# Mixture-of-experts stage pipelined by one pair of experts, with 2 MB weight units, row-half attention scores and router sums in column quarters

**Profiler page.** One profiled execution on the slowest core, in us unless ns is written; L12 is line 12 of the kernel. 1 busy time (PEld: TensorE's weight loads), 2 busy tenths in 40 slices (PEclk: granted clock), 3 DMA queues, 4 the chain that ended last, 5 costly groups with the idle time before them and its releaser, 6 DMA issues.

```text
span 1314.2 us, 14959 instructions
## 1 busy us (share of the span) xinstructions
PE 1186.3 (90%) x5921; PEld 663.6 (50%) x5921; DVE 256.1 (19%) x478; ACT 174.8 (13%) x297; POOL 0.9 (0%) x6
## 2 busy tenths in 40 slices
PE   8999999999898999898989889798989898897987
PEld 6878877888844534344343424243443434242433
DVE  2144322311202202021120202020211202020202
ACT  2233211100201101011010101010110101010101
POOL 0000000000000000000000000000000000000000
PEclk9999999999999999999999999999999999999998
DMA  9622232344599999999999999999999999999995
GB/s 382 264 97 96 97 128 96 128 142 147 215 392 385 386 411 416 418 418 416 420 414 422 414 422 413 421 416 418 418 416 420 414 423 414 421 415 420 416 417 194
DMA packets 78893, 446.29 MB, mean 340 GB/s; under 512 B 6896, under 2 KB 8048, under 8 KB 41232
## 3 DMA queue, kind: packets, MB, share of 16 engines
q1 hardware_dynamic: 78384, 443.64, 83.5%
q10 hardware_dynamic: 480, 2.23, 0.4%
HBM read 444.80 MB, written 1.05 MB: 339 GB/s over the span
## 4 chain that ended last, share of the span: by engine, by line
PE 65%; DMA 23%; DVE 7%; issue 2%; ACT 1%; SPq 1%; DVEq 0%
DMA ring<-in_w_gate_up 23%; PE ps L422 20%; PE ps L694 17%; PE ps L658 17%; DVE arena L1133 3%; PE ps L704 2%; PE ps L667 2%; DVE arena L1147 2%; DVE arena L1149 2%; DVE arena L1146 1%; DMA ring<-in_mix_w 1%; ACT arena L902 1%; PE ps L495 1%; PE ps L463 1%; PE ps L679 0%
## 5 line engine op out<-in xcount | busy, mean ns | idle before, releaser
L658 PE MATMUL ps<-ring,arena 128*64 128x512 f32 x1984 | 443.6, 595 | 86.7 <-DMA ring<-in_w_gate_up 73.1
L658 PEld LDWEIGHTS ps<-ring,arena 128*64 128x64 f32 x1984 | 157.9, 137 | 371.5 <-issue 345.4
L422 PE MATMUL ps<-arena,ring 128*128 128x256 f32 (+1 forms) x1184 | 270.6, 385 | 1.4 <-DVE arena L1048 1.1
L694 PE MATMUL ps<-ring,arena 128*64 128x512 f32 x1008 | 225.6, 600 | 22.6 <-DVE arena L1149 22.6
L422 PEld LDWEIGHTS ps<-arena,ring 128*128 128x128 f32 x1184 | 223.1, 191 | 37.3 <-issue 5.3
L694 PEld LDWEIGHTS ps<-ring,arena 128*64 128x64 f32 x1008 | 70.2, 138 | 156.4 <-issue 130.7
L1140 DVE COPY arena<-ps 128x1024 f32<-128x1024 f32 x16 | 19.6, 1225 | 574.1 <-PE ps L658 574.1
L893 ACT ACTIVATE arena<-ps 128x1024 f32<-128x1024 f32 x16 | 16.4, 1024 | 518.8 <-PE ps L658 518.8
L638 PE MATMUL ps<-arena 128*128 128x128 f32 x512 | 62.2, 281 | 1.5 <-DVE arena L1133 1.5
L638 PEld LDWEIGHTS ps<-arena 128*128 128x128 f32 x512 | 59.8, 195 | 5.0 <-issue 5.0
L704 PE MATMUL ps<-arena 128*128 128x256 f32 x256 | 62.0, 386 | 0.0
(11 more groups left out here) (173 smaller groups left out, 485.7 us busy)
## 6 DMA issues: line engine op xcount, KB each, us to landing
ring<-in_w_gate_up SPq DMA_DIRECT2D x248, 1024.0 KB, 18.6
ring<-in_w_down SPq DMA_DIRECT2D x126, 1024.0 KB, 20.0
ring<-in_mix_w SPq DMA_DIRECT2D x37, 1024.0 KB, 4.9
arena<-in_w_gate_up SPq DMA_DIRECT2D x8, 1024.0 KB, 10.2
arena<-in_w_down SPq DMA_DIRECT2D x2, 1024.0 KB, 16.1
arena<-in_consts ACTq DMA_DIRECT2D x1, 1424.0 KB, 12.4
arena<-in_xT SPq DMA_DIRECT2D x2, 544.0 KB, 5.1
out<-arena SPq DMA_DIRECT2D x4, 256.0 KB, 2.6
```

The costliest lines, as they stand in the source:

```text
L422: last = mm(ps[:, PROJ + half, 0:rhs.shape[-1]], w[:, k, half * P:(half + 1) * P], rhs, start=(k == 0), stop=(k == KC - 1))
L658: last = mm(ps[half, GATE + b], xeT[:, j, half], w[x][:, b * 512:(b + 1) * 512], start=(j == 0), stop=(j == 7))
L694: last = mm(ps[half, UP + b], e_act[:, k, half], w[x][:, f * D + b * 512:f * D + (b + 1) * 512], start=(k == 0), stop=(k == 7))
```

**Old kernel.**

| what | value |
|---|---|
| measured time, median of 3 | 1317.79 us |
| the profiled execution: its time, its span | 1316.01 us, 1314.2 us |
| TensorE busy | 1186.3 us, 90% of the span |
| VectorE, ScalarE busy | 256.1 us, 174.8 us |
| read from HBM | 444.80 MB, of which 402.7 MB are expert weights |
| chain of waits that ended last | PE 65%, DMA 23%, VectorE 7% |
| gate-up matmuls (L658) | 443.6 us busy, 73.1 us idle for the DMA of w_gate_up |
| down matmuls (L694) | 225.6 us busy, 22.6 us idle for VectorE's activation |
| DMA in 40 slices of 32.9 us | about 100 to 150 GB/s in slices 3 to 10, 385 to 424 GB/s in slices 12 to 39 |

**Task.**

```python
# mixing part, scores: q (heads 16, head width 64), k (2 key heads)
s = einsum('bqhgd,bkhd->bhgqk', q_blk, keys) * scale
# feed-forward part
logits = rms_norm(h) @ w_router + b_router            # 1024 x 32
top_logit, top_idx = lax.top_k(logits, 4)
top_w = softmax(top_logit)
gu = xb @ w_gate_up[e] + b_gate_up[e]                 # 1024 x 2048 for each expert e
gate, up = split(gu, 2)
gate, up = minimum(gate, 7.0), clip(up, -7.0, 7.0)
act = (up + 1.0) * gate * sigmoid(1.702 * gate)
y_e = act @ w_down[e] + b_down[e]                     # 1024 x 1024 for each expert e
out = h + sum over the chosen e of top_w * y_e
```

**Modification.**

- Weight units of the experts are 2 MB and take two neighbouring slots of the ring: four units of gate-up and two of down for each expert, each partition reading 16 KB in one piece. Rows are dealt to partitions accordingly (two neighbouring rows of gate-up, four of down), and the gathered tokens, the hidden columns and the gate-up bias are stored in that order. Three units of arena space replace six of 1 MB.
- TensorE computes gate-up of pair n+1 and then down of pair n. Down has PSUM banks of its own; a pair's output goes through two banks and is added to the residual in SBUF by VectorE in four parts.
- The last pair's last down units are fetched and multiplied in halves.
- Scores use 64 rows for each key head instead of zero-padded 128.
- Router sums use four column quarters, each with two chunks of the width; a small matmul folds the quarters, after a ScalarE copy. The gate-up bias is rearranged once by sixteen small matmuls.

The diff, cut to its core:

```diff
-SPARES, REUSED = 6, 4
+DOUBLES, SPARES = SLOTS // 2, 3
...
-        spare = (r_att[:, 0:2048], r_rg, r_tmp, con[:, at:at + 2048], r_p[:, 768:768 + 2048], r_u[:, 0:2048])
+        spare = (arena[:, end_p - 2048:end_p + 2048], arena[:, end_rg - 4096:end_rg], arena[:, decay_at:decay_at + 4096])
...
+        def double(d):
+            return ring[:, 2 * d:2 * d + 2].rearrange("p a b -> p (a b)")
+        def first_place(q):
+            if q in (3, 4):
+                return spare[q - 3], spare_landed[q - 3], 16
+            d = {0: 1, 1: 2, 2: 3, 5: 4, 6: 5, 7: 0}[q]
+            return double(d), pair_landed[d], 16
+        def place(m, q):
+            if isinstance(m, int) and m == 0 and q == 0:
+                return spare[2], spare_landed[2], 16
+            return double(q % DOUBLES), pair_landed[q % DOUBLES], 32 * m + 16 * ((q + 5) // DOUBLES + 1)
...
-                    e = bass.ds(2 * lap + x, 1)
-                    if j < 8:
-                        dst = place
-                        src = w_gate_up[e, j * P:(j + 1) * P, :].rearrange("o p n -> (o p) n")
-                    else:
-                        r = 2 * (j - 8) * P
-                        dst = place.rearrange("p (c n) -> p c n", c=2)
-                        src = w_down[e, r:r + 2 * P, :].rearrange("o (c p) n -> (o p) c n", p=P)
...
+            def gate_up_source(lap, q):
+                i, x = divmod(q, 2)
+                return w_gate_up[bass.ds(2 * lap + x, 1), :, :].rearrange("o (i p j) n -> (o p) i (j n)", i=4, j=2)[:, i]
+            def down_source(lap, q):
+                g, x = divmod(q, 2)
+                return w_down[bass.ds(2 * lap + x, 1), :, :].rearrange("o (g p j) n -> (o p) g (j n)", g=2, j=4)[:, g]
+            def slot_free(m, q):
+                if q >= 6:
+                    sp.wait_ge(gu_used, 8 * m + q + 3)
+                elif q < 2:
+                    sp.wait_ge(gu_used, 8 * m + q + 7)
+                else:
+                    sp.wait_ge(dn_used, 4 * m + q - 5)
+            def first_units():
+                for q in range(8):
+                    if q < 3:
+                        sp.wait_ge(proj_done, 2 * (27 + 2 * q + 1))
+                    elif q < 5:
+                        sp.wait_ge(proj_read, AT[("wr", KC - 1)] + 1)
                     else:
...
+                        sp.wait_ge(proj_done, 2 * min(NU, 33 + 2 * (q - 5) + 1))
+                    dst, arrived, _ = first_place(q)
+                    sp.dma_start(dst, gate_up_source(0, q)).then_inc(arrived, 16)
+            def second_units():
+                for q in range(12):
+                    if q == 0:
+                        sp.wait_ge(u2_turned, 2)
+                    elif q < 4:
+                        sp.wait_ge(gu_used, q)
+                    elif q < 7:
+                        sp.wait_ge(gu_used, q + 2)
                     else:
...
-                    else:
...
+                        slot_free(0, q)
+                    dst, arrived, _ = place(0, q)
+                    src = gate_up_source(1, q) if q < 8 else down_source(0, q - 8)
                     sp.dma_start(dst, src).then_inc(arrived, 16)
...
+            def pair_units(m, lap, lap_before):
+                for q in range(12):
+                    dst, arrived, _ = place(1, q)
+                    slot_free(m, q)
+                    src = gate_up_source(lap, q) if q < 8 else down_source(lap_before, q - 8)
+                    sp.dma_start(dst, src).then_inc(arrived, 16)
+            def last_units(m):
+                for q in range(2):
+                    dst, arrived, _ = place(1, q)
+                    slot_free(m, q)
+                    sp.dma_start(dst, down_source(15, q)).then_inc(arrived, 16)
+                for h in range(2):
+                    for q in (2, 3):
+                        if h == 0:
+                            slot_free(m, q)
+                        part = slice(2048 * h, 2048 * (h + 1))
+                        sp.dma_start(double(q)[:, part], down_source(15, q)[:, part]).then_inc(tail_landed[2 * h + q - 2], 16)
+            first_units()
+            second_units()
             sp.wait_ge(pairs_ready, 1)
...
+            last_m = sp.value_load(last_m_i[0:1, :], min_val=14, max_val=62)
+            with sp.Fori(1, last_m + 1) as m:
+                lap = sp.compute_val((m + 1) & 15)
+                before = sp.compute_val(m & 15)
+                pair_units(m, lap, before)
+            last_units(last_m + 1)
...
-                for x in range(2):
-                    mm(ps[:, SCORE + x, 0:B1K], qT[:, j, 0:BLK], kz[:, x, 0:B1K], start=True, stop=True)
-                    last = mm(ps[:, SCORE + x, B1K:SCW], qT[:, j, BLK:TOK], kz[:, x, :], start=True, stop=True)
+                heads = (slice(0, DH), slice(DH, P))
+                for x, f in enumerate(heads):
+                    mm(ps[:, SCORE + x, 0:B1K], qT[f, j, 0:BLK], k_two[f, 0:B1K], start=True, stop=True)
+                for x, f in enumerate(heads):
+                    last = mm(ps[:, SCORE + x, B1K:SCW], qT[f, j, BLK:TOK], k_two[f, :], start=True, stop=True)
...
-            def route(k):
-                pe.wait_ge(u2_ready, k + 1)
-                pe.wait_ge(h_sq, k + 1)
-                for t in range(2):
-                    block_t = slice(t * P, (t + 1) * P)
-                    mm(ps[:, LOGIT, t * EXPERTS:(t + 1) * EXPERTS], u2T[:, k, block_t], w_rt[:, k],
-                       start=(k == 0 and t == 0), stop=(k == KC - 1), skip_group_check=True)
-                    at = 2 * EXPERTS + t
-                    last = mm(ps[:, LOGIT, at:at + 1], hsq[:, k, block_t], ones[:, 0:1],
-                              start=False, stop=(k == KC - 1), skip_group_check=True)
-                last.then_inc(logit_done, 1)
+            def route(g):
+                pe.wait_ge(u2_ready, 4 * g + 4)
+                for i in range(4):
+                    mm(ps[EXPERTS * i:EXPERTS * (i + 1), LOGIT, 0:TOK], w_rt[:, 4 * g + i], u2T[:, 4 * g + i],
+                       start=(g == 0), stop=(g == 1), skip_group_check=True)
+                pe.wait_ge(h_sq, 4 * g + 4)
+                for i in range(4):
+                    last = mm(ps[EXPERTS * i:EXPERTS * (i + 1), LOGIT, TOK:2 * TOK], ones[:, 0:EXPERTS], hsq[:, 4 * g + i],
+                              start=False, stop=(g == 1), skip_group_check=True)
+                return last
             for k in range(KC):
                 project(AT[("out", k)])
-                if k >= 1:
-                    route(k - 1)
-            route(KC - 1)
+                if k == 5:
+                    route(0)
+            route(1).then_inc(logit_done, 1)
             for t in range(2):
                 for k in range(KC):
                     last = turn(ps[:, Y + 2 * t + k // 4, (k % 4) * P:(k % 4 + 1) * P], u2T[:, k, t * P:(t + 1) * P], ident)
                 last.then_inc(u2_turned, 1)
+            fold = const("fold")
+            pe.wait_ge(parts_read, 1)
+            for t in range(2):
+                last = mm(folded_sq[:, t:t + 1], part_sq[:, t * P:(t + 1) * P], fold[:, 0:1],
+                          start=True, stop=True)
+            last.then_inc(h_folded, 1)
+            pe.wait_ge(parts_read, 2)
+            for t in range(2):
+                last = mm(folded[:, t * EXPERTS:(t + 1) * EXPERTS], part_logit[:, t * P:(t + 1) * P], fold,
+                          start=True, stop=True)
+            last.then_inc(logit_folded, 1)
+            for a in range(4):
+                for j in range(4):
+                    last = mm(ps[EXPERTS * a:EXPERTS * (a + 1), BIAS, j * P:(j + 1) * P],
+                              ident.rearrange("p (i j) -> p j i", j=4)[:, j], b_gu_quarter[:, a], start=True, stop=True)
+            last.then_inc(bias_turned, 1)
...
+            def gate_up(n, where):
                 pe.wait_ge(xe_ready, n + 1)
                 if not (isinstance(n, int) and n == 0):
-                    pe.wait_ge(eout_ready, 2 * n)
-                    pe.wait_ge(selwT_ready, n)
-                halves = (slice(0, CAP), slice(CAP, 2 * CAP))
-                for j in range(8):
-                    w = [unit_landed(n, 2 * j + x) for x in range(2)]
-                    for b in range(4):
-                        for x, half in enumerate(halves):
-                            last = mm(ps[half, GATE + b], xeT[:, j, half], w[x][:, b * 512:(b + 1) * 512],
-                                      start=(j == 0), stop=(j == 7))
-                            if b == 3:
-                                last.then_inc(units_used, 1)
+                    pe.wait_ge(up_biased, n)
+                for i in range(4):
+                    w = [landed_unit(where(2 * i + x)) for x in range(2)]
+                    for jj in range(2):
+                        j = 2 * i + jj
+                        for b in range(4):
+                            at = jj * 2048 + b * 512
+                            for x, half in enumerate(halves):
```

(265 more changed lines are left out.)

104 lines of the change are left out of this document (32 added, 72 removed).

**Outcome.** The kernel now needs 1.3% less time.

The changed kernel takes 1300.13 us (median of four runs, 1299.43 to 1300.82) against 1317.74 us for the kernel before on the same chip. The ratio is 0.9871, with a 95% interval from 0.9858 to 0.9883: 1.3% faster.

A forecast was written before the change was run, and what follows sets the result against it. The prediction took the weight stream to bound the kernel from about 350 us on; rate 14, start 2 and tail 4 us less sum to 20 less, 1298 us, set at 1299 for what may go wrong, between 1286 and 1315.

The forecast's parts named there:

- The bound: From about 350 us on, the weight stream bounds the kernel; removing TensorE's activation wait is worth nothing by itself mid-stretch.
- The rate term: Speed of the weight stream with 16 KB pieces: a middle leaning to the cautious side, 14 us less.
- The law: Weight stream: a fixed cost per piece gives about 430 GB/s at 16 KB, 936 us for 402.7 MB against 963.
- The start term: Scores, router, first refill and idle queues in the first pairs: together 2 us less.
- the router's fold: Router, ahead of the experts: it loses about 4 us and gets 1 to 2 us back by its fold.
- The pauses: First pairs of experts: larger units may leave the queues idle a few us more.
- The tail term: From the stream's end to the kernel's end: about 14 us instead of 18, 4 us less.
- The scores' row halves: Scores, before the experts: if the two row halves overlap, some 5 us go.

**Why the prediction was right, and where its terms were not.**

The prediction was 1299 us, between 1286 and 1315, and the kernel measured 1300.13 us. The total was right, but in part by luck: two of the three terms behind it were not, and their errors cancelled.

- **The bound was right.** It said that the weight stream sets the time, and that taking the wait for VectorE's activation off TensorE is worth nothing by itself in the long middle stretch. In a steady stretch of 230 us TensorE is busy 207 us after the change and the queues never pause. The 22.6 us in which down waited for VectorE turned into 35.0 us in which down waits for its weights. With all of the change in place but weight pieces of 4 and 8 KB as before, the kernel took 1321.21 us, 0.35% more than before the change. The new order was not run alone, so its own worth there is not shown beyond that.
- **The main cause is the size of the pieces.** With 16 KB instead of 8 and 4 KB that a partition reads in one go, the steady rate rose from 418 to 428.5 GB/s. That is 22.5 us over the 383.8 MB that follow once the first buffer is free again (918.2 less 895.7), and 21.6 us by the runs with and without the large pieces. In the kernel before, down pieces of 8 KB alone took 8.0 us off, with the units and the order as they were.
- **The rate term was mis-sized.** The prediction worked out 430 GB/s from a fixed cost per piece, and then took 14 us, a cautious middle. The law was sound, as the rate at 16 KB was 428.5 GB/s, and the caution was the larger error: 14 instead of 22.5 us. Taken in full the law would have given 27 us (963 less 936), 4.5 too many, since the weights fetched ahead don't count and the rate came out a little lower.
- **The start term failed.** It said 2 us less, and the start cost 11.0 us: 1.8 until the first refill, that is until the first gate-up matmuls free a buffer, and 9.2 in pauses behind it. It has two parts.
  - The way to the first gate-up. The projections did end 6.5 us earlier. But the forecast gave back only 1 to 2 us for the router's fold, and from the last projection to the gather it took 13.0 instead of 8.9 us, 4.1 us more. The sixteen matmuls that rearrange the bias weren't counted at all; without them that way was 1.4 us shorter. The other 2.7 us or so lie with the second half of the router sums, the turning of the tokens and the fold; their shares are not separated.
  - The pauses, which are the larger part. The prediction allowed "a few us" for them. Gate-up of pair 0 ends at 389.8 us, and the next unit comes free only when gate-up of pair 1 is through a quarter of its work, which starts at 403.3 us. Between them stand copies, turns, the bias of pair 0, a gather of 3.8 us, another copy and the adding of the down bias, and in the first pair no down fills the gap. The transfers wait for the gate-up matmuls up to 23.2 us, and from 404 to 412 us the queues move nothing. TensorE's clock adds to it: after stretches in which TensorE was busy 2.53 and 2.92 of 4 us, the granted clock is 0.57 from 404 to 408 us, so most of that stretch is at the lower of its two levels, and 12 matmuls are counted in it, where the next 4 us have 22. That puts the refill off by an estimated 1.8 us (10 matmuls at 4/22 us each).
- **The tail term was right.** It said 4 us less, 14 us from the end of the stream to the end of the kernel instead of 18; they measured 16.2 and 19.9 us, 3.7 less. As it said, TensorE arrives at the last down unit with a backlog: it has 7.02 us of down matmuls and 3.85 us of adding back to do from 1284.48 us on, after the last byte at 1282.8 us.
- **The scores' row halves do overlap**, as was assumed with an "if": from the first to the last scores it took 76.4 us instead of 79.4, so they are worth 3 us and not the 5 of the forecast. The two executions of other kernels with row halves took 76.5 us, and the other one without them 79.4 us. The matmuls over 272 columns take 0.46 us for both key heads together, where each head took 0.46 us before; those over 144 columns take 0.45 us for both where each took 0.25 us, so the short ones gain almost nothing.

In sum: rate -22.5 instead of -14, start +11.0 instead of -2, tail -3.7 instead of -4, which is -15.2 us on the spans of 1314.2 and 1299.0 us against the -20 of the forecast's sum. By the medians of the measured times it is -17.6 us; the profiled execution of the kernel before was 1.8 us below its median.

**What to carry to other kernels.**

Where the weight stream bounds a kernel, look at its steady rate over each stretch of equal pieces before the engines' waits. Here the rate brought 22.5 us, and the rest of the change cost more than it gained. Compare the rate in two such stretches, work out the fixed cost of a piece, and choose the layout in which a partition reads one long piece. Overlap of the engines showed here only at the two ends, where the stream starts or stops. And a first pair needs its own account: add up which buffer each refill waits for until the pipeline is full. Larger units and the longer pipeline together raised these pauses from 8.9 to 18.1 us; what each did is not separated.

**What the runs showed of the hardware.**

If each of the 16 DMA engines that the profile counts has a sixteenth of the rate, a piece took 4,096 x 16 / 410e9 = 159.8 ns at 4 KB, 310.6 ns at 8 KB (422 GB/s) and 611.8 ns at 16 KB (428.5 GB/s). Two pieces of 4 KB cost 9.0 ns more than one of 8 KB, and two of 8 KB cost 9.4 ns more than one of 16 KB. So both steps fit an estimated fixed cost of about 9 ns a piece, give or take 1 ns for the rounding of the rates. What the cost consists of, no run shows. Without it, the same numbers give 16,384 x 16 / (611.8 - 9.2) ns = 435 GB/s.

The Trainium skill, "DMA: Bandwidth & Descriptors", section Bandwidth ("Where 436 GB/s comes from"), gives 435.2 GB/s as the ceiling of the ports into SBUF. The trace agrees: no steady stretch is above it (429 GB/s is the highest of the long windows), and the estimate of the rate without the fixed cost comes to that number.

A second thing: small matmuls on a waiting engine were partly free. Of 4.77 us of them only about 1.4 us showed on the way to the first gather.
